# Two-component attention scores in turns on two halves of TensorE's rows, and a new order around them

## The chip, the cores and the metric

The kernel runs on one core of a Trainium2 chip. The metric is the time of one execution on the device in microseconds. Six engines matter: TensorE (PE; PEld are its weight loads), VectorE (DVE), ScalarE (ACT), GpSimd (POOL), and SyncE (SP), which issues the transfers of weights. Each works through its own list in order; semaphores hold one back until another is done.

## The reference

Two layers over 256 positions of width 1024. Each layer projects the normed input to 2832 columns and feeds three mixers: a causal convolution of width 31, a differential attention, and a gated linear attention (GLA). Their outputs go through an output projection. Then layer 0 has a dense feed-forward part and layer 1 a mixture of 8 experts; both end with a gated embedding.

```python
z = hn @ w_in[i]
(c_a, c_g, d_q, d_k, d_v, g_q, g_k, g_v, g_r, g_z) = jnp.split(z, split_at, axis=-1)
y_conv = conformer_conv(c_a, c_g, ...)          # 31 taps over 256 channels, layer norm, silu
# differential attention: 4 heads, 2 components of width 64 each, blocks of 128 queries
s = jnp.einsum('bqhcd,bkhcd->bhcqk', q_blk, k) * scale
s = jnp.where(allowed, s, -jnp.inf)
pr = jax.nn.softmax(s, axis=-1)
a = pr[:, :, 0] - lam * pr[:, :, 1]
o = jnp.einsum('bhqk,bkhv->bqhv', a, v)
y_gla = gla_mixer(g_q, g_k, g_v, g_r, g_z, ...)
h = h + jnp.concatenate([y_conv, y_diff, y_gla], axis=-1) @ w_out[i]
```

## The kernel before

Weights stream from HBM as tiles of 1 MB (128 x 2048 numbers) through a ring of six buffers `raw`. ScalarE rounds each tile to a high part `w_hi` (`split_hi`, L316), VectorE subtracts it to get the low part `w_lo` (`split_lo`, L322); each has three buffers. TensorE multiplies three products per piece (L331 to L333): high by high, high by low, low by high. A tile is 24 such products of 512 columns in most places. TensorE counts finished tiles in `tile_used`, and a split of tile c waits for tile c - 3.

The order on each engine is written out by hand, in one function per engine and stage. `in_proj` goes through six blocks of columns, two tiles ("halves") each, into PSUM banks 0 and 1 (even blocks) or 2 and 3 (odd blocks); ScalarE moves each finished block to `z`. Between tiles stand small pieces of the mixers. Block 3 brings the GLA gate, blocks 1 and 2 the queries and keys, block 4 the attention's values and block 5 the GLA's query, key and value.

The attention works on two sets of queries, t = 0 (128 queries, 128 keys) and t = 1 (128 queries, 256 keys). `scores` on TensorE (L1626) makes, for each component c and head i, a product with 64 rows of contraction: component 0 lies in partitions 0 to 63, component 1 in 64 to 127. A mask is added by a product of one row (L1638). In the profile a product of full-precision numbers stands as two passes, so four products are x8. `row_max` on VectorE (L1028) takes the maxima, `exps` on ScalarE (L603) the exponentials, `differences` on VectorE (L1039) the first component minus lambda times the second, `probs_T` transposes the result on TensorE (L1493) and copies it on ScalarE (L609), and `values` (L1656) multiplies by the values. Set 0 is made in block 4, set 1 between the two halves of block 5.

The convolution is 62 instructions on VectorE, 31 taps for each of two groups of channels (`taps`, L951). They are dealt out by hand: `TAPS_FIRST` and `TAPS_SECOND` say how many stand before and after the second weight split of each block, and the 13 left over stand in `mixer`. `mixer` has on each engine the values, the GLA's state (state products L1679, state on VectorE L1098, outputs L1687) and the scaling of the attention's outputs (L1056, low part L1068). `out_proj` on TensorE starts when both attention outputs are split, and has the mean (L1705) and the variance (L1711) of the convolution's layer norm among its products. Tiles 12 to 15 are the output projection's in layer 0, tiles 66 to 69 in layer 1; "tile 13" below stands for its second one.

## Time and profile before

| | |
|---|---|
| median of 3 runs | 1494.98 us (1493.73 to 1495.72) |
| the profiled execution | 1493.63 us |
| its span | 1491.8 us |
| mean granted TensorE clock | 0.989 |
| VectorE busy | 1187.2 us (80%) |
| ScalarE busy | 1008.9 us (68%) |
| DMA | 445.39 MB, mean 299 GB/s |

The span runs from the first to the last instruction. The granted clock is a share of 2.4 GHz: 1.00 is full, 0.50 is 1.2 GHz, and a value between is a stretch with some of each. Layer 0's attention lies at about 58 to 101 us of the span, layer 1's at about 397 to 439 us. The experts take most of the rest. A row of the timeline gives the start and the length of a run of like instructions; the length reaches to the end of the last one, which overlaps the start of the next, so that the distance of two starts is the better measure of how long something held TensorE.

### The profile page before, as it was taken

What the parts mean: (1) busy time and instruction counts of PE and PEld (TensorE: products, weight loads), DVE (VectorE), ACT (ScalarE), POOL (GpSimd) and SP (SyncE); (2) the same over time, 40 slices, a digit from 0 to 9 for tenths busy, and PEclk for the clock granted to TensorE, in tenths of its full rate; (3) what the DMA queues carried; (4) which work ended last, traced back from release to release, by engine and by line L of the source; (5) the groups of instructions that cost most, each with busy time, mean ns of one, the idle gap of its engine ahead of it and who ended that gap; (6) DMA issues with size and microseconds to landing.
All of it is one profiled execution on the core that took longest, in us unless ns stands there. A gap on an engine that the chain in (4) does not pass through costs nothing. (4 is left out here: it accounts for less than half of the span.)

```text
span 1491.8 us, 19220 instructions
## 1 busy us (share of the span) xinstructions
PE 1451.6 (97%) x6703; PEld 1197.0 (80%) x6703; DVE 1187.2 (80%) x974; ACT 1008.9 (68%) x910; POOL 23.7 (2%) x30
## 2 busy tenths in 40 slices
PE   8989999999989899999999999999999999999997
PEld 6868888877877688888888888888888888888875
DVE  6886545557877788888888888888888888888995
ACT  6656344456656677777777777777777777777765
POOL 3000000000000000000000000000000000000100
PEclk9989999999989999999999999999999999999999
DMA  9814555544514699999999999999999999999980
GB/s 352 330 57 168 199 195 174 193 169 152 190 57 170 232 371 376 368 371 371 355 371 375 377 378 369 384 338 379 376 376 373 379 350 369 375 367 381 425 322 29
DMA packets 65806, 445.39 MB, mean 299 GB/s; under 512 B 7586, under 2 KB 7784, under 8 KB 13928
## 3 DMA queue, kind: packets, MB, share of 16 engines
q1 hardware_dynamic: 60328, 431.13, 75.8%
q0 software_dynamic: 2992, 9.50, 1.6%
q10 hardware_dynamic: 2448, 4.26, 0.8%
q8 instruction: 23, 0.38, 0.1%
q14 instruction: 15, 0.12, 0.0%
HBM read 434.90 MB, written 9.96 MB: 298 GB/s over the span
## 5 line engine op out<-in xcount | busy, mean ns | idle before, releaser
L322 DVE TENSOR_TENSOR w_lo<-raw,w_hi 128x2048 fp32r<-128x2048 f32 x409 | 929.1, 2280 | 203.8 <-ACT w_hi L316 203.1
L316 ACT ACTIVATE w_hi<-raw 128x2048 fp32r<-128x2048 f32 x409 | 779.4, 1910 | 287.9 <-PE ps L333 282.8
L331 PE MATMUL ps<-w_hi,x_hi 128*128 128x512 f32 (+1 forms) x1184 | 470.0, 397 | 16.0 <-DVE w_lo L322 6.3
L333 PE MATMUL ps<-w_hi,x_lo 128*128 128x512 f32 (+1 forms) x1184 | 461.0, 389 | 0.0
L332 PE MATMUL ps<-w_lo,x_hi 128*128 128x512 f32 (+1 forms) x1184 | 460.5, 389 | 0.0
L331 PEld LDWEIGHTS ps<-w_hi,x_hi 128*128 128x128 f32 x1184 | 224.4, 189 | 65.1 <-DVE w_lo L322 10.3
L333 PEld LDWEIGHTS ps<-w_hi,x_lo 128*128 128x128 f32 x1184 | 223.9, 189 | 46.9
L332 PEld LDWEIGHTS ps<-w_lo,x_hi 128*128 128x128 f32 x1184 | 224.4, 190 | 42.9
L331 PE MATMUL ps<-w_hi,ff_hi 128*128 128x512 f32 x528 | 205.7, 389 | 1.4 <-DVE ff_lo L1234 1.4
L333 PE MATMUL ps<-w_hi,ff_lo 128*128 128x512 f32 x528 | 205.6, 389 | 0.0
L332 PE MATMUL ps<-w_lo,ff_hi 128*128 128x512 f32 x528 | 205.5, 389 | 0.0
L331 PEld LDWEIGHTS ps<-w_hi,ff_hi 128*128 128x128 f32 x528 | 99.1, 188 | 22.1 <-DVE ff_lo L1234 1.6
L333 PEld LDWEIGHTS ps<-w_hi,ff_lo 128*128 128x128 f32 x528 | 99.1, 188 | 20.6
L332 PEld LDWEIGHTS ps<-w_lo,ff_hi 128*128 128x128 f32 x528 | 99.1, 188 | 20.4
L331 PE MATMUL ps<-w_hi,xb_hi 128*128 128x512 f32 x208 | 82.1, 395 | 0.0
L333 PE MATMUL ps<-w_hi,xb_lo 128*128 128x512 f32 x208 | 81.1, 390 | 0.0
L332 PE MATMUL ps<-w_lo,xb_hi 128*128 128x512 f32 x208 | 80.9, 389 | 0.0
L808 ACT ACTIVATE z<-ps 128x512 f32<-128x512 f32 x56 | 33.4, 597 | 37.8 <-PE ps L333 37.8
L1493 PE MATMUL ps<-cst,z 128*128 128x128 f32 x340 | 50.6, 273 | 3.2 <-DVE z L1056 1.4
L1493 PEld LDWEIGHTS ps<-cst,z 128*128 128x128 f32 x340 | 40.8, 138 | 14.0 <-DVE z L1056 2.7
L951 DVE SCALAR_TENSOR_TENSOR yc<-uT,vcol,yc 128x256 f32<-128x256 f32 x120 | 49.6, 478 | 0.1
L333 PEld LDWEIGHTS ps<-w_hi,xb_lo 128*128 128x128 f32 x208 | 39.0, 188 | 8.3
(268 smaller groups left out, 780.6 us busy)
## 6 DMA issues: line engine op xcount, KB each, us to landing
raw<-moe_w_gu_d SPq DMA_DIRECT2D x224, 1024.0 KB, 6.9
raw<-moe_w_down_d SPq DMA_DIRECT2D x112, 1024.0 KB, 7.3
raw<-ffn_w_gu_d SPq DMA_DIRECT2D x22, 1024.0 KB, 4.7
raw<-w_in_d SPq DMA_DIRECT2D x18, 1024.0 KB, 4.8
raw<-ffn_w_down_d SPq DMA_DIRECT2D x11, 1024.0 KB, 4.7
raw<-w_out_d SPq DMA_DIRECT2D x8, 1024.0 KB, 6.8
raw<-ple_w_gate_d SPq DMA_DIRECT2D x8, 1024.0 KB, 4.9
y_rows<-zeros POOLq DMA_DIRECT2D x1, 4608.0 KB, 38.6
```

Source lines behind the costliest of these rows:

```text
L316: nc.scalar.activation(w_hi[:, c % SPLIT, 0:w], raw[:, c % RING, 0:w], ACT.Copy).then_inc(hi_ready, 1)
L322: nc.vector.tensor_tensor(w_lo[:, c % SPLIT, 0:w], raw[:, c % RING, 0:w], w_hi[:, c % SPLIT, 0:w].bitcast(F32), ALU.subtract).then_inc(lo_ ...
L331: nc.tensor.matmul(acc, xh, wh, start=start, stop=False)
L332: nc.tensor.matmul(acc, xh, wl, start=False, stop=False)
L333: return nc.tensor.matmul(acc, xl, wh, start=False, stop=stop)
L808: nc.scalar.activation(silu_g[:, :], ps[:, 0, :], ACT.Silu).then_inc(m_silu, 1)
L951: ins = nc.vector.scalar_tensor_tensor(out=yc[:, j, :], in0=src, scalar=w, in1=yc[:, j, :], op0=ALU.mult, op1=ALU.add)
L1493: return nc.tensor.transpose(dst, src, ident[0:n, 0:n])
```

## The change

1. `scores` goes through the heads outside and the components inside, so that neighbouring products use rows 0 to 63 and 64 to 127 of the array in turns. The mask products use 64 rows of each half instead of one row, also in turns. Both components signal their own end.
2. Set 1's scores move from between the halves of block 5 into its first half, after three of its four pieces (18 of 24 products). The transposes of set 0 move into the second half, after 18 of 24 products.
3. The differences of set 0 are kept in `z` (where the keys were) instead of `probs`, through the new function `prob`, so that set 1's exponentials need not wait for set 0's transposes.
4. On ScalarE, set 1's exponentials come right after the split of tile 12, and the split of tile 13 comes after the copy of set 0's transposes. In the mixer, the copies of set 1's transposes come first.
5. On VectorE, all 62 taps now stand in `in_proj`; the low split of tile 12 moves behind the differences of set 1, and that of tile 13 into the mixer.
6. In the output projection, the mean comes before the whole second part instead of in its middle.

```diff
-            TAPS_FIRST, TAPS_SECOND = (0, 8, 8, 4, 8, 2), (0, 10, 0, 5, 0, 4)
+            TAPS_FIRST, TAPS_SECOND = (0, 8, 8, 4, 12, 2), (0, 10, 0, 11, 7, 0)
@@ TensorE, in_proj
+                        def late_scores():
+                            pe.wait_ge(z_ready, 8 * l + Z_DONE[4])
+                            pe.wait_ge(exp_ready, 2 * HEADS * (TT * l + 1))
+                            scores(l, 1)
+
+                        between, at = None, 1
+                        if l and (b, half) == (0, 0):
+                            between = lambda: norm_T(3, 1)
+                        if b == 5:
+                            between, at = (late_scores, lambda: probs_T(l, 0))[half], 2
@@ TensorE, scores
-                for c in range(2):
-                    for i in range(HEADS):
+                for i in range(HEADS):
+                    for c in range(2):
                         nc.tensor.matmul(score(t, c, i), qT[c * DH:(c + 1) * DH, i, t * P:(t + 1) * P],
                                          kT[c * DH:(c + 1) * DH, i, 0:n], start=i % per_bank == 0, stop=False)
-
-                    for i in range(0, HEADS, per_bank):
+                for i in range(0, HEADS, per_bank):
+                    for c in range(2):
+                        rows = slice(c * DH, (c + 1) * DH)
                         bank = (6 + c) if t == 0 else (0, 6)[c] + i // 2
                         ins = nc.tensor.matmul(ps[:, bank, :].rearrange("p (i n) -> p i n", n=n)[:, :, n - CHUNK:],
-                                               cst[0:1, K_MASK:K_MASK + P],
-                                               cst[0:1, K_ONES:K_ONES + CHUNK].rearrange("p (o n) -> p o n", o=1)
-                                               .broadcast_to([1, per_bank, CHUNK]), start=False, stop=True)
+                                               cst[rows, K_MASK:K_MASK + P],
+                                               cst[rows, K_ONES:K_ONES + CHUNK].rearrange("p (o n) -> p o n", o=1)
+                                               .broadcast_to([DH, per_bank, CHUNK]), start=False, stop=True)
@@ both
+        def prob(t, c, i):
+
+            if t == 0:
+                return z[:, c, C_DK + i * P:C_DK + (i + 1) * P]
+            return probs[:, HEADS * c + i, :]
@@ ScalarE, in_proj
-                    split_hi(act, c + 3)
+                    if b < 5:
+                        split_hi(act, c + 3)
...
                     if b == 5:
 
+                        exps(l, 1)
                         act.wait_ge(rev_ready, l + 1)
...
                         probs_T(l, 0)
-                        exps(l, 1)
+                        split_hi(act, c + 3)
@@ ScalarE, mixer
+                probs_T(l, 1)
                 act.wait_ge(gqT_ready, l + 1)
...
                 o_square(l, 0)
-                probs_T(l, 1)
@@ VectorE, in_proj
-                    if b < 5:
+                    if b < 4:
                         split_lo(dve, c + 4)
...
+                    taps(l, n, n + TAPS_SECOND[b])
+                    n += TAPS_SECOND[b]
                     if b == 4:
+                        row_max(l, 1)
...
                         differences(l, 0)
...
+                    if b == 5:
+                        differences(l, 1)
+                        split_lo(dve, T_OUT[l])
@@ VectorE, mixer (six calls of taps go)
+                split_lo(dve, T_OUT[l] + 1)
                 lower_mix(l, 2, slice(6, 8), ps[:, 6, :].rearrange("p (j n) -> p j n", j=2), vcol[:, l, V_GLA:V_GLA + 1])
@@ TensorE, out_proj
-                part(1, (0,))
                 mean(l)
-                part(1, (1,))
+                part(1, (0, 1))
```

TensorE, layer 0, from the cumulative sums of the GLA's gate (L1615, L1618) to the first product of block 5's second half, before. L1633 are score products (set 1), L1638 masks, L1493 the transposes of set 0.

```order
L1615 MATMUL ps<-z,cst 128x128 [waits la_ready]
L1615 MATMUL ps<-z,cst 128x128
L1618 MATMUL ps<-cst,z 128x2 x2
L1633 MATMUL ps<-xn 128x256 [waits exp_ready,z_ready]
L1633 MATMUL ps<-xn 128x256 x3
L1638 MATMUL ps<-cst 128x2x64 x2
L1633 MATMUL ps<-xn 128x256 x4
L1638 MATMUL ps<-cst 128x2x64 x2
L1493 MATMUL ps<-cst,probs 128x128 [waits a_ready]
L1493 MATMUL ps<-cst,probs 128x128 x3
L331 MATMUL ps<-w_hi,x_hi 128x512 [waits lo_ready]
```

The same stretch now, from the first score of set 1 (L1640; masks L1646) to the cumulative sums (L1626, L1629), which the second half follows:

```order
L1640 MATMUL ps<-xn 128x256 [waits exp_ready,z_ready]
L1640 MATMUL ps<-xn 128x256 x7
L1646 MATMUL ps<-cst 128x2x64 x4
L331 MATMUL ps<-w_hi,x_hi 128x512
L332 MATMUL ps<-w_lo,x_hi 128x512
L333 MATMUL ps<-w_hi,x_lo 128x512
L331 MATMUL ps<-w_hi,x_hi 128x512
L332 MATMUL ps<-w_lo,x_hi 128x512
L333 MATMUL ps<-w_hi,x_lo 128x512
L1626 MATMUL ps<-z,cst 128x128 [waits la_ready]
L1626 MATMUL ps<-z,cst 128x128
L1629 MATMUL ps<-cst,z 128x2 x2
```

The scores are one run of eight products and four masks instead of two runs each; they stand ahead of six products and of the cumulative sums, and the transposes have gone into the second half.

ScalarE, layer 0, from the move of block 4's result to `z` (L575) through both splits, before. L561 and L563 are the GLA's decays, L609 the copy of set 0's transposes, L603 the exponentials of set 1.

```order
L575 ACTIVATE z<-ps,small 128x512 [waits tile_used]
L575 ACTIVATE z<-ps,small 128x512
L316 ACTIVATE w_hi<-raw 128x2048 [waits tile_used,raw_landed0]
L316 ACTIVATE w_hi<-raw 128x2048 [waits tile_used,raw_landed1]
L561 ACT_TABLE_LOAD
L561 ACTIVATE z<-ps 128x256 [waits rev_ready]
L563 ACTIVATE decay<-ps 128x4
L609 ACTIVATE aT<-ps 128x512 [waits aT_ready]
L603 ACTIVATE probs,row_sum<-ps,neg_max 128x256 [waits neg_max_ready]
L603 ACTIVATE probs,row_sum<-ps,neg_max 128x256 x3
```

And now, to the move of block 5's result (the second L583); L609 are the exponentials of set 1, L569 and L571 the decays, L615 the copy:

```order
L583 ACTIVATE z<-ps,small 128x512
L316 ACTIVATE w_hi<-raw 128x2048 [waits tile_used,raw_landed0]
L609 ACT_TABLE_LOAD
L609 ACTIVATE probs,row_sum<-ps,neg_max 128x256 [waits neg_max_ready]
L609 ACTIVATE probs,row_sum<-ps,neg_max 128x256 x3
L609 ACTIVATE probs,row_sum<-ps,neg_max 128x256 [waits neg_max_ready]
L609 ACTIVATE probs,row_sum<-ps,neg_max 128x256 x3
L569 ACTIVATE z<-ps 128x256 [waits rev_ready]
L571 ACTIVATE decay<-ps 128x4
L615 ACTIVATE aT<-ps 128x512 [waits aT_ready]
L316 ACTIVATE w_hi<-raw 128x2048 [waits tile_used,raw_landed1]
L583 ACTIVATE z<-ps,small 128x512 [waits tile_used]
```

The exponentials have moved ahead of the decays and the copy, and the second split (`raw_landed1`, tile 13) stands between the copy and the move of block 5's result.

VectorE, layer 0, from the second tap run of block 3 (L951) to the last low split before the differences (L322), before. L978 is the gate's bias, L1028 the maxima, L1003 the gate's logarithm.

```order
L951 SCALAR_TENSOR_TENSOR yc<-uT,vcol,yc 128x256 [waits tap_done] x5
L978 TENSOR_TENSOR z<-ps,b_gate 128x256 [waits gpre_ready]
L322 TENSOR_TENSOR w_lo<-raw,w_hi 128x2048 [waits hi_ready]
L1028 TENSOR_REDUCE neg_max<-ps 128x8 [waits scores_ready]
L951 SCALAR_TENSOR_TENSOR yc<-uT,vcol,yc 128x256 [waits tap_done] x8
L1003 SCALAR_TENSOR_TENSOR z<-z 128x256 [waits gln_ready]
L322 TENSOR_TENSOR w_lo<-raw,w_hi 128x2048 [waits hi_ready]
```

And now (taps L957, bias L984, maxima L1035, logarithm L1006):

```order
L957 SCALAR_TENSOR_TENSOR yc<-uT,vcol,yc 128x256 [waits tap_done] x11
L984 TENSOR_TENSOR z<-ps,b_gate 128x256 [waits gpre_ready]
L322 TENSOR_TENSOR w_lo<-raw,w_hi 128x2048 [waits hi_ready]
L1035 TENSOR_REDUCE neg_max<-ps 128x8 [waits scores_ready]
L957 SCALAR_TENSOR_TENSOR yc<-uT,vcol,yc 128x256 [waits tap_done] x12
L1006 SCALAR_TENSOR_TENSOR z<-z 128x256 [waits gln_ready]
L957 SCALAR_TENSOR_TENSOR yc<-uT,vcol,yc 128x256 [waits tap_done] x7
L1035 TENSOR_REDUCE neg_max<-ps 128x4 [waits scores_ready] x2
```

Eleven taps instead of five stand ahead of the bias, twelve and seven instead of eight behind the maxima; tile 12's low split has left this place, and the maxima of set 1 follow the taps.

## Rows read from the trace of the kernel before

**Rows 1.** The page: busiest groups of two engines and TensorE's share. us, mean ns, idle before.
```profile
PE 1451.6 (97%) x6703; PEld 1197.0 (80%) x6703; DVE 1187.2 (80%) x974; ACT 1008.9 (68%) x910; POOL 23.7 (2%) x30
...
L322 DVE TENSOR_TENSOR w_lo<-raw,w_hi 128x2048 fp32r<-128x2048 f32 x409 | 929.1, 2280 | 203.8 <-ACT w_hi L316 203.1
L316 ACT ACTIVATE w_hi<-raw 128x2048 fp32r<-128x2048 f32 x409 | 779.4, 1910 | 287.9 <-PE ps L333 282.8
```

**Rows 2.** Waits of the program: engine, line, releaser: us in total, times, longest.
```profile
ACT w_hi L316 <- PE ps L333: 282.8, 290, 4.8
...
PE ps L331 <- DVE x_lo L1068: 3.3, 2, 1.6
```

**Rows 3.** Windows, TensorE alone: length, busy (instructions), clock, DMA share, GB/s.
```profile
58.72:62.05 3.33, 3.33 (x21) 1.00 1.01 424
74.47:81.06 6.59, 6.59 (x26) 0.76 0.48 159
...
412.65:419.48 6.83, 6.83 (x26) 0.73 0.43 154
...
81.82:84.77 2.95, 2.95 (x9) 0.50 0.00 0
```

**Rows 4.** Order of time, TensorE, layer 0, block 5: start, us, instruction, count.
```profile
68.16 0.39 PE L331 MATMUL ps<-w_hi,x_hi 128*128 128x512 f32 x1
...
73.60 0.60 PE L1615 MATMUL ps<-z,cst 128*128 128x128 f32 x4
...
74.47 1.99 PE L1633 MATMUL ps<-xn 64*128 64x256 f32 x8
76.40 0.71 PE L1638 MATMUL ps<-cst 1*128 1x128 f32 x4
77.03 2.95 PE L1633 MATMUL ps<-xn 64*128 64x256 f32 x8
...
88.76 1.05 PE L1656 MATMUL ps<-z,aT 128*128 128x128 f32 x8
```

**Rows 5.** Order of time, TensorE's weight loads, second component of set 0.
```profile
60.43 0.96 PEld L1633 LDWEIGHTS ps<-xn 64*128 64x128 f32 x8 [0.33 <-issue]
```

**Rows 6.** Order of time, VectorE, block 4 and 5; the last row is layer 1.
```profile
58.22 2.06 DVE L951 SCALAR_TENSOR_TENSOR yc<-uT,vcol,yc 128x256 f32<-128x256 f32 x5
62.69 0.42 DVE L978 TENSOR_TENSOR z<-ps,b_gate 128x256 f32<-128x256 f32 x1 [2.41 <-PE ps L1608]
...
77.27 0.18 DVE L1035 RECIPROCAL factor<-row_sum 128x4 f32<-128x4 f32 x1
...
78.99 1.22 DVE L1028 TENSOR_REDUCE neg_max<-ps 128x4 f32<-128x1024 f32 x1
...
86.49 0.18 DVE L1035 RECIPROCAL factor<-row_sum 128x4 f32<-128x4 f32 x1 [1.11 <-ACT probs L603]
...
400.87 0.42 DVE L978 TENSOR_TENSOR z<-ps,b_gate 128x256 f32<-128x256 f32 x1 [3.22 <-PE ps L1608]
```

**Rows 7.** Order of time, ScalarE, block 5 and mixer; the last row is layer 1.
```profile
71.09 1.25 ACT L575 ACTIVATE z<-ps,small 128x512 f32<-128x512 f32 x2
...
82.70 0.47 ACT L603 ACTIVATE probs<-ps,neg_max 128x256 f32<-128x256 f32 x1
...
92.23 1.11 ACT L609 ACTIVATE aT<-ps 128x512 f32<-128x512 f32 x2
...
409.26 1.25 ACT L575 ACTIVATE z<-ps,small 128x512 f32<-128x512 f32 x2
```

**Rows 8.** Order of time, TensorE, mixer, output projection, layer 1's values; then a window, all engines.
```profile
91.47 1.98 PE L1679 MATMUL ps<-z,kx_half 128*128 128x256 f32 x8 [0.56 <-DVE kx_half L1082]
...
108.21 0.58 PE L331 MATMUL ps<-w_hi,x_hi 128*128 128x512 f32 x1
...
426.94 1.05 PE L1656 MATMUL ps<-z,aT 128*128 128x128 f32 x8
...
101.26:105.70 4.44, 4.44 (x12) 3.45 (x13) 4.37 (x11) 0.00 (x0) 0.00 (x0) 0.62 0.02 4
```

More of the change, by code:

```diff
@@ L602, in exps @@
                         m = HEADS * c + i
-                        nc.scalar.activation(probs[:, m, 0:n], score(t, c, i), ACT.Exp, bias=neg_max[:, t, m:m + 1],
+                        nc.scalar.activation(prob(t, c, i), score(t, c, i), ACT.Exp, bias=neg_max[:, t, m:m + 1],
                                              accum_out=row_sum[:, t, m:m + 1]).then_inc(exp_ready, 1)
@@ L980, in in_proj @@
                                                 ALU.add).then_inc(gbias_ready, 1)
[L981 to L983 removed]
+                    if b < 5:
+                        split_lo(dve, c + 3)
                     if b == 0:
@@ L997, in in_proj @@
                     n += TAPS_FIRST[b]
-                    if b == 5:
-                        differences(l, 1)
                     if b == 4:
@@ L1014, in in_proj @@
                         differences(l, 0)
-                    taps(l, n, n + TAPS_SECOND[b])
-                    n += TAPS_SECOND[b]
-                return n
+                    if b == 5:
+                        differences(l, 1)
+                        split_lo(dve, T_OUT[l])
+                assert n == 2 * TAPS
             def row_max(l, t):
@@ L1074, in lower_o, with mixer @@
                           vcol[:, l, V_SUB:V_SUB + 1], slice(t * P, (t + 1) * P))
-            def mixer(l, n):
+            def mixer(l):
                 dve.wait_ge(gexp_ready, 2 * l + 2)
@@ L1084, in mixer @@
                 o_sums(l, 0)
-                taps(l, n, n + 2)
-                n += 2
                 for c in range(4):
@@ L1106, in mixer @@
                         o_sums(l, 1)
-                taps(l, n, n + 1)
                 o_scale(l, 1)
-                taps(l, n + 1, n + 2)
                 lower_o(l, 0, 0)
@@ L1115, in mixer @@
                 lower_o(l, 1, 1)
-                taps(l, n + 2, n + 4)
                 dve.wait_ge(gstd_ready, l + 1)
@@ L1123, in mixer @@
                                         ALU.mult).then_inc(gon_ready, 1)
-                taps(l, n + 4, 2 * TAPS)
+                split_lo(dve, T_OUT[l] + 1)
                 lower_mix(l, 2, slice(6, 8), ps[:, 6, :].rearrange("p (j n) -> p j n", j=2), vcol[:, l, V_GLA:V_GLA + 1])
@@ L1219, in _ @@
                     norm_rstd(3)
-                mixer(l, in_proj(l))
+                in_proj(l)
+                mixer(l)
                 out_proj(l)
@@ L1561, in in_proj @@
                             x_ready(q, 1)
-                        columns(T_IN[l] + 2 * b + half, None, 2 * (b % 2), c1 - c0, half, lambda k: x_parts(q, k),
-                                (lambda: norm_T(3, 1)) if l and b == 0 and half == 0 else None)
+                        def late_scores():
[7 more added lines that the diff above has]
+                            between, at = (late_scores, lambda: probs_T(l, 0))[half], 2
+                        columns(T_IN[l] + 2 * b + half, None, 2 * (b % 2), c1 - c0, half, lambda k: x_parts(q, k), between, at=at)
                         if (l, b, half) == (0, 1, 0):
```

21 lines of the change are left out of this document (6 added, 15 removed).

## The prediction

> **What bounds the kernel now.** I read the page first, then the waits of the whole program, then the order of time around the attention of each layer. TensorE is the bound: it is busy 97% of the span [rows 1]. The waits say the same from the other side: ScalarE's largest wait, 282.8 us, is for TensorE to release weight buffers, and the longest that TensorE waits for the mixer's inputs is 3.3 us in both layers together [rows 2]. So time taken from TensorE, or from a wait in front of it, should move everything behind it by as much. It is to be had in two places per layer: block 5 of the input projection with the scores amid it, and the mixer, where TensorE waits for VectorE.
>
> The windows put a price on the scores [rows 3]. Set 0 takes 3.33 us. Set 1 takes 6.59 us in layer 0 and 6.83 in layer 1, at a mean granted clock of 0.76 and 0.73. The clock falls from 2.4 to 1.2 GHz while the second component's products run, and stays low afterwards: 81.82 to 84.77 us is at 0.50, and dense products there run at half their rate. The timeline splits set 1 [rows 4]: the first component's four products are eight passes, from 74.47 to 76.40 (1.93 us), its masks take until 77.03 (0.63). The second component's same passes take 4.03 us, from 77.03 to 81.06.
>
> **The change, part by part.**
>
> *Set 1 of the scores.* The passes are as many as before, 16 for products and 8 for masks, now with the components in turns on array rows 0 to 63 and 64 to 127. Nothing in the trace before shows two halves at work together, so I take two bounds. If nothing overlaps, it is twice the first component at full clock: 2 x (1.93 + 0.63) = 5.1 us. If the halves run wholly beside each other, it is one component: 2.6 us. Between them stands the rate of weight loads: eight loads of a score group take 0.96 us [rows 5], 0.12 each, so 24 are 2.9 us one by one. I take 2.8, near this row, since a product pass takes 0.24 us (1.93/8), twice a load.
>
> A change of row group has a price in the trace: after the masks, which use one array row, the weight loads stand idle 0.33 us with no releaser but issue [rows 5]. The Trainium skill (TensorEngine Tiling (Array Packing), Key Properties) says that a change of the tiling mode, not of the tile alone, drains TensorE, and that tiles of one mode load and multiply in parallel. The row of the masks agrees with the first half; no row shows the second. By this rule the new masks, 64 rows high like the products, cost no drain, and set 1 comes to the 2.6 end.
>
> *Set 0.* Between 1.7 (half) and 3.33 us by the same bounds; I take 2.3. None of this second reaches the end in layer 0. The gate bias on VectorE started at 62.69 after 2.41 us idle waiting for TensorE [rows 6], but six more taps now stand ahead of it (five took 2.06, starts 0.40 apart, so six are 2.4) and it starts at 62.65. In layer 1 VectorE had 3.22 us idle, so it starts at 400.05 instead of 400.87: 0.8 gained. The maxima of set 0, the exponentials and ScalarE's move of block 4 hang on it, in an order that is unchanged.
>
> *The new wait.* Set 1 now stands ahead of the last six products of the first half of block 5. It writes banks 0 and 1, so it waits until ScalarE has moved block 4's result out: that began at 71.09 and took 1.25 us [rows 7]. Before, TensorE came to set 1 at 74.47, and the wait was covered. Now it is there at 62.59 - 1.05 + 5.44 (24 products, 68.16 to 73.60 [rows 4]) + 4.08 (18 products) = 71.1, and waits until 72.34. Behind it stand six products and the gate's cumulative sums. In layer 1 it is 409.26 + 1.25 - 0.8 = 409.7.
>
> *From there to the end of block 5,* layer 0: 72.34 + 2.8 (set 1) + 1.36 (six products) + 0.87 (cumulative sums, 73.60 to 74.47) + 4.08 (18 products) + 0.76 (transposes of set 0's weights, 81.06 to 81.82) + 1.36 = 83.6, before it was 88.76 [rows 4]: 5.2 earlier. This is at full clock throughout, as dense products now come between the sparse parts; if it falls as before, up to 1.7 comes back. Layer 1: 409.7 + 11.2 = 420.9 against 426.94, where the values started [rows 8]: 6.0. VectorE is not late: maxima from 75.2, two of 1.23; 0.9 of small work in layer 0 alone; differences 1.7 (77.27 to 78.99 [rows 6]): done at 80.3, needed at 81.5. The exponentials of set 1 start 1.2 us after set 1 ends, at 76.4, and take 3.8 (82.70 [rows 7] to 86.49 less VectorE's start-up [rows 6]): done at 80.2, so the differences of set 1, behind two taps, are there at 83.1, needed at 84.6.
>
> *Mixer.* Thirteen taps (0.40 each, 5.2 us) leave VectorE's mixer, a weight split of 2.28 us enters it. The late thing is now ScalarE: it copies set 0's transposes (0.6, until 82.8), then splits tile 13 (1910 ns [rows 1]) before it may move block 5's result out (1.25), until 86.0; then the two copies (1.11 [rows 7]) and the query's (0.4), so the state products start at 87.4 instead of 91.47 [rows 8]: 4.1. From there to the output projection, at 101.26, it took 9.79 us; four of the taps, 1.6 us, stood in VectorE's chain, but part of that only turns into waits for ScalarE's squares. I take 0.9 off. So the output projection starts 5.0 earlier in layer 0, and by the same sum 5.9 in layer 1.
>
> *Output projection.* The mean now comes ahead of twelve products in one piece rather than between two sixes, one change between kinds of product less: the first product after such a change is recorded at 0.58 us rather than 0.39 [rows 8]. I count 0.3 per layer with the hole ahead of the variance. Tile 13's low part is split only after the gated output (97.9), done at 100.1; the mean ends at about 100.1 at full clock: nothing lost. Twelve products take 4.44 us at a clock of 0.62 [rows 8], against 12 x 0.227 = 2.7 at full: 1.7 are lost there now. A mixer with fewer holes may keep the clock; I count 0.5 per layer, with 0 and 1.7 as the ends.
>
> **Sum.** 5.0 + 5.9 + 2 x 0.3 + 2 x 0.5 = 12.5 us, off the profiled execution's own 1493.63 (span 1491.8, 1.8 around it): 1481.1. The median of the runs shown lies 1.35 higher; I add it: 1482.5.
>
> **Rivals.**
>
> *The halves do not overlap.* For it: no row shows matrix products of two row groups at once. Set 1 is then 5.1, 2.3 lost per layer, and over 5 us of waiting and half-height products can bring the clock down again, as it did within set 1 in both layers; I count half of 1.7 per layer. 12.5 - 4.6 - 1.7 = 6.2: 1488.8. Against it: a weight load takes half the time of a pass, so loads alone would not stop two halves.
>
> *Every change of half costs what a change of row group costs now.* This one ends slower. Its place is both sets: 12 changes in set 1, 10 in set 0, each about 0.33 us [rows 5]. Set 1 is 5.1 + 4.0 = 9.1, set 0 is 3.3 + 3.3, which puts the gate bias and with it block 4's result 2.6 later. In layer 0 block 5 ends at 72.34 + 2.6 + 9.1 + 8.4 = 92.4, 3.7 late; layer 1 is 2.9 late. Less the 1.0 won behind each, 4.6 lost, more with the clock low: 1499.5. It decides from about 0.28 us per change, where set 1 reaches 8.4 us. Against it: both halves are 64 rows high, and no load within a group has such a hole.
>
> *The clock stays full in every place.* Then the output projection gives 1.7 per layer, not 0.5: 14.9, so 1480.
>
> *ScalarE's new order makes a longer wait in the mixer.* Tile 13's split stands ahead of block 5's result and the copies ahead of the query's. If these do not find the gaps that I give them, 2 us more per layer: 8.5, so 1486.5.
>
> **How the numbers follow.** The forecast as summed has 0.48, no overlap 0.22, full clock 0.12, a longer wait in the mixer 0.12, a cost per change of half 0.06. The range of eight in ten goes from 1478 to 1490.5: below, set 1 at 2.6 and full clock (15.3 off, 1479.7) and the runs' own spread of 1 us; above, no overlap with the clock low in both sets. About 0.2%, 3 us, is what a measurement of this kernel tells from no change. Faster by more: all but the slow rival and the worst of no overlap and of the mixer wait, 0.84. Within: 0.10. Slower: 0.06.
>
> **What would show it.** Set 1 from first to last pass in about 2.8 us, with passes of the two components starting less than 0.12 us apart; TensorE waiting for block 4's result ahead of it, about 1.2 us in layer 0, less in layer 1; clock 1.00 over the whole of block 5; block 5 ending 5 to 6 us earlier, the state products 4 to 5; VectorE waiting for ScalarE in the mixer where it ran taps. The prediction is wrong if set 1 takes over 4 us, if the clock falls within block 5, or if the output projection starts less than 4 us earlier per layer.

## The result, and the profile after

| | before | after |
|---|---|---|
| median | 1495.32 us (1493.73 to 1495.72, 4 runs) | 1477.19 us (1476.08 to 1479.35, 4 runs) |
| the profiled execution, its span | 1493.63, 1491.8 us | 1476.08, 1474.3 us |
| mean granted clock | 0.989 | 0.997 |

The ratio is 0.9882 (95% interval 0.9867 to 0.9897): faster, by 18.1 us (1.2%). Measured again beside other kernels (experiment 12) it took 1479.03 us (median of 4, ratio 0.9894, 0.9877 to 0.9910), 16.6 less than the kernel before. The forecast was 1482.5, range 1478 to 1490.5: the direction was right, the gain was forecast too small, and the first median lies 0.8 us below the range.

The first view is the page. Its busy row stands beside that of [rows 1], and the row of the granted clock shows 9 in every slice, where before two of the forty were at 8 (the second fence).

```profile
span 1474.3 us, 19220 instructions
...
PE 1432.0 (97%) x6703; PEld 1183.5 (80%) x6703; DVE 1187.0 (81%) x974; ACT 1007.7 (68%) x910; POOL 23.7 (2%) x30
...
PEclk9999999999999999999999999999999999999999
```

```profile
PEclk9989999999989999999999999999999999999999
```

TensorE issues as many instructions as before and is busy 19.6 us less; VectorE and ScalarE do the same work. So the gain is in how fast TensorE's own instructions went, or how far they ran side by side. The order of time shows where: TensorE in block 5 and the mixer of layer 0 (start, duration, instruction, count, wait ahead of it).

```profile
72.32 2.00 PE L1640 MATMUL ps<-xn 64*128 64x256 f32 x16 [1.57 <-ACT z L583]
74.15 0.61 PE L1646 MATMUL ps<-cst 64*128 64x128 f32 x8
74.69 0.50 PE L331 MATMUL ps<-w_hi,x_hi 128*128 128x512 f32 x1
...
83.05 1.05 PE L1664 MATMUL ps<-z,aT 128*128 128x128 f32 x8
...
86.80 1.97 PE L1686 MATMUL ps<-z,kx_half 128*128 128x256 f32 x8 [0.90 <-ACT gqT L637]
...
92.45 1.08 PE L1694 MATMUL ps<-state,gqT 128*64 128x256 f32 x8 [1.46 <-DVE state L1102]
```

Set 1, 6.59 us in [rows 3], takes 2.37 (72.32 to 74.69). Sixteen product passes of both components end 2.00 us after the first starts, where eight passes of one component took 1.99 [rows 4]: two halves of the array run beside each other at no cost. The weight loads do the same. Those of set 0, which no long pass holds back, show it best: 16 loads take 0.97 us where [rows 5] has 0.96 for eight of one component. Set 0's loads in layer 0, then set 1's:

```profile
58.77 0.97 PEld L1640 LDWEIGHTS ps<-xn 64*128 64x128 f32 x16 [0.22 <-issue]
...
72.32 1.60 PEld L1640 LDWEIGHTS ps<-xn 64*128 64x128 f32 x16 [1.99 <-ACT z L583]
73.94 0.63 PEld L1646 LDWEIGHTS ps<-cst 64*128 64x128 f32 x8
```

The waits of TensorE over the whole program (in total, times, longest) show the new one (L1640), and that the old one at the output projection (L331) is nearly unchanged: 3.1 us, 3.3 in [rows 2].

```profile
PE ps L331 <- DVE x_lo L1074: 3.1, 2, 1.6
PE ps L1694 <- DVE state L1102: 2.9, 2, 1.5
...
PE ps L1640 <- ACT z L583: 2.3, 2, 1.6
...
PE ps L1686 <- ACT gqT L637: 1.8, 2, 0.9
```

The last view is windows of TensorE (length, busy and count, granted clock, DMA share, GB/s): set 1, the rest of block 5 and the start of the output projection in layer 0, set 1 and output projection in layer 1, and the only stretch of low clock between the start and the last few microseconds.

```profile
72.32:74.69 2.37, 2.37 (x24) 1.00 0.00 0
74.69:83.05 8.36, 8.36 (x44) 1.00 0.00 0
95.69:103.30 7.61, 7.61 (x37) 1.00 0.32 118
402.12:404.49 2.37, 2.37 (x25) 1.00 0.00 0
425.43:433.01 7.58, 7.58 (x36) 1.00 0.35 125
465.10:468.50 3.40, 3.40 (x18) 0.50 0.15 54
```

**The places, before and after.** Each number is the start of an instruction in the order of time of the two profiles. "After the variance" is the first product behind the variance in the output projection, "layer 1" its first transposes of the gate, where set 0 begins.

| start of | before | after | earlier by | forecast |
|---|---|---|---|---|
| values of block 5, layer 0 | 88.76 | 83.05 | 5.7 | 5.2 |
| state products, layer 0 | 91.47 | 86.80 | 4.7 | 4.1 |
| output projection, layer 0 | 101.26 | 95.69 | 5.6 | 5.0 |
| after the variance, layer 0 | 110.78 | 103.30 | 7.5 | 5.8 |
| layer 1 | 396.58 | 389.08 | 7.5 | 5.8 |
| output projection, layer 1 | 439.44 | 425.43 | 14.0 | 11.7 |
| after the variance, layer 1 | 448.94 | 433.01 | 15.9 | 12.5 |
| end of the span | 1491.8 | 1474.3 | 17.5 | 12.5 |

The last 1.6 us came behind the attention: before, two stretches of low clock of 3.4 us lie among routing and experts (480.7 to 484.1, 511.4 to 514.8), after, one. Experiment 12 shows that their number differs between executions of one kernel, so these 1.6 us can't be put down to the change.

### The profile page after: what moved, and what is told of

Read it like the earlier page. It is cut to its first block and busy times, and to the rows that moved or that the text cites. A ratio compares the mean times of both kernels' runs of the same rounds, so it can differ in the third digit from the quotient of the medians.

```text
span 1474.3 us, 19220 instructions
## 1 busy us (share of the span) xinstructions
PE 1432.0 (97%) x6703; PEld 1183.5 (80%) x6703; DVE 1187.0 (81%) x974; ACT 1007.7 (68%) x910; POOL 23.7 (2%) x30
## 5 line engine op out<-in xcount | busy, mean ns | idle before, releaser
L322 DVE TENSOR_TENSOR w_lo<-raw,w_hi 128x2048 fp32r<-128x2048 f32 x409 | 929.0, 2280 | 198.1 <-ACT w_hi L316 197.4
L331 PE MATMUL ps<-w_hi,x_hi 128*128 128x512 f32 (+1 forms) x1184 | 467.3, 395 | 15.3 <-DVE w_lo L322 6.3
L331 PEld LDWEIGHTS ps<-w_hi,x_hi 128*128 128x128 f32 x1184 | 222.4, 188 | 63.9 <-DVE w_lo L322 10.5
L331 PE MATMUL ps<-w_hi,ff_hi 128*128 128x512 f32 x528 | 205.6, 389 | 1.4 <-DVE ff_lo L1236 1.4
L331 PEld LDWEIGHTS ps<-w_hi,ff_hi 128*128 128x128 f32 x528 | 99.1, 188 | 22.1 <-DVE ff_lo L1236 1.7
L331 PE MATMUL ps<-w_hi,xb_hi 128*128 128x512 f32 x208 | 82.1, 395 | 0.0
L957 DVE SCALAR_TENSOR_TENSOR yc<-uT,vcol,yc 128x256 f32<-128x256 f32 x120 | 48.8, 477 | 0.1
```

The lines of the kernel that those rows point to most:

```text
L322: nc.vector.tensor_tensor(w_lo[:, c % SPLIT, 0:w], raw[:, c % RING, 0:w], w_hi[:, c % SPLIT, 0:w].bitcast(F32), ALU.subtract).then_inc(lo_ ...
L331: nc.tensor.matmul(acc, xh, wh, start=start, stop=False)
L957: ins = nc.vector.scalar_tensor_tensor(out=yc[:, j, :], in0=src, scalar=w, in1=yc[:, j, :], op0=ALU.mult, op1=ALU.add)
```

## The experiments

All times are medians; the kernel before, run again beside each group of kernels, took 1495.5 to 1495.8 us. Because the low stretches among the experts differ between executions of one kernel (the last experiment), a kernel's effect is read at two places before them: how much earlier than before layer 1 begins with set 0's scores (396.89 before; the changed kernel 389.40), and how much earlier the first product after the variance of layer 1 comes (448.94; 433.01). The first difference is layer 0's gain, the second less the first is layer 1's. They are read from one profile of each kernel; the changed kernel's two profiles give 7.5 and 7.4, 8.4 and 8.4.

| kernel | time | ratio (95%) | gain, layer 0 / 1 |
|---|---|---|---|
| changed | 1477.19 | 0.9882 (0.9867 to 0.9897) | 7.5 / 8.4 |
| old order, masks of 64 rows | 1483.63 | 0.9924 (0.9908 to 0.9941) | 4.6 / 5.3 |
| old order, new scores | 1483.12 | 0.9912 (0.9896 to 0.9929) | 5.5 / 6.4 |
| new order, old scores | 1488.88 | 0.9951 (0.9935 to 0.9968) | 1.6 / 3.1 |
| new order, 64 rows, one component after the other | 1482.20 | 0.9905 (0.9889 to 0.9922) | 5.6 / 6.5 |
| new order, in turns, masks of one row | 1480.51, one run | | 6.8 / 7.7 |
| new order, mean in its old place | 1480.20 | 0.9897 (0.9881 to 0.9914) | 6.5 / 7.5 |
| new order, old taps | 1483.92 | 0.9925 (0.9905 to 0.9944) | 5.7 / 5.4 |
| new order, set 1 between the halves | 1481.53 | 0.9911 (0.9894 to 0.9929) | 5.9 / 6.7 |

**1. The old order with the new scores** (label b_halves).

```diff
-                for c in range(2):
-                    for i in range(HEADS):
+                for i in range(HEADS):
+                    for c in range(2):
...
-                                               cst[0:1, K_MASK:K_MASK + P],
+                                               cst[rows, K_MASK:K_MASK + P],
```

> The kernel before, with the scores alone changed: components in turns on the two halves of the rows, masks 64 rows high. My account (halves work side by side wherever they stand): set 0 from 3.3 to 1.6 us, set 1 from 6.6 and 6.8 to about 2.4, per layer 1.7 + 4.2 less on TensorE, and the slow clock in block 5 (1.4 us of slower products per layer) gone: block 5 ends about 7 us earlier in layer 0 if VectorE and ScalarE keep up, the waits for the weights of set 0 taking back 1 to 3 of it; total 8 to 12 us faster than the kernel before, 1484 to 1487. The rival (the new order is what pays, the halves only fit into it): 3 us or less faster, since TensorE then waits for VectorE's differences of set 0 between the halves of block 5.

Measured: 12.7 us faster than before, two thirds of the whole and a little more than the 8 to 12 expected. No low clock in block 5 or at the output projection. The wait that was expected between the halves is there: with the scores done sooner, TensorE waits for set 0's differences, in layer 0 and layer 1.

```profile
77.20 0.66 PE L1493 MATMUL ps<-cst,probs 128*128 128x128 f32 x4 [2.02 <-DVE probs L1039]
...
408.97 0.66 PE L1493 MATMUL ps<-cst,probs 128*128 128x128 f32 x4 [1.11 <-DVE probs L1039]
```

But this edit holds two things, turns and masks; experiment 5 parts them.

**2. The new order with the components one after the other,** masks of 64 rows (label a_serial).

```diff
-                for i in range(HEADS):
-                    for c in range(2):
+                for c in range(2):
+                    for i in range(HEADS):
...
-                for i in range(0, HEADS, per_bank):
-                    for c in range(2):
+                    for i in range(0, HEADS, per_bank):
```

> The changed kernel with one component after the other again (masks 64 rows high, all else as changed). My account: set 1 takes 4.5 us instead of 2.4 (16 product passes at 0.213, 8 mask passes at 0.11), and after 1.6 us of waiting the clock falls again in block 5 of at least one layer; 1.6 x 2 = 4 us slower at full clock, 6 to 8 with the clock low: 1481 to 1485. The rival (the order pays, the halves do not): within 2 us of the changed kernel, 1479 or less.

Measured: set 1 in 4.20 us, neither 5.1 as in the forecast's rival nor 4.5 as expected here, and the clock, which was expected to fall in block 5, did not. Window rows of this kernel: set 1 in both layers, then the rest of block 5.

```profile
72.45:76.65 4.20, 4.20 (x24) 1.00 0.00 0
404.06:408.26 4.20, 4.20 (x26) 1.00 0.00 0
76.65:84.96 8.31, 8.31 (x43) 1.00 0.00 0
```

So the turns are worth 1.83 us (4.20 - 2.37) in set 1, and 1.9 us per layer at the places of the table. That is 3.9 of the 15.9.

**3. The new order, in turns, masks of one row** (label a_onerow), one run only.

```diff
-                                               cst[rows, K_MASK:K_MASK + P],
+                                               cst[0:1, K_MASK:K_MASK + P],
```

> The changed kernel with masks of one row again, products in turns. If a change of row group costs a drain as the trace before suggested, one drain of about 0.1 to 0.3 us before and after the masks of each set, and the masks of the two components no longer run side by side: set 1 from 2.4 to about 3.2 us, set 0 from 1.6 to about 2.4; 1.5 to 2 us slower over both layers. If the drain does not exist and masks are only limited by their own passes: 0.5 us a set.

Measured: set 1 in 3.01 us (72.36 to 75.37), 0.64 more; 0.7 us per layer. Set 0 takes 2.06 instead of 1.52, which the start of set 1 does not feel in either layer. The weight loads show the hole of [rows 5] again, once:

```profile
74.29 0.96 PEld L1645 LDWEIGHTS ps<-cst 1*128 1x128 f32 x8 [0.33 <-issue]
```

The clock stayed full through both blocks 5 here too. So with masks of one row, the turns alone are worth 5.2 and 4.6 us per layer against the new order with the old scores (experiment 6), where the clock fell.

**4. The old kernel with six idle products ahead of the output projection's wait** (label b_fill), against the low clock there.

```diff
+                idle_products(6, 5)
                 pe.wait_ge(mixlo_ready, 4 * l + 2)
```

> The kernel before with six products of zeros on TensorE in the hole of 1.65 us ahead of each output projection (into bank 5, unused there); nothing else. If the clock falls there because of the holes, it now stays at full: the first twelve products take 2.8 us instead of 4.44 in each layer, 1.6 us faster per layer, 3.2 in all: 1491.5 to 1492.5. The rival (the fall comes from the sparse mixer before it, or products of zeros do not count): no change in time, clock still 0.5 after the start of the output projection.

Measured: 1494.28, ratio 0.9988 (0.9974 to 1.0003): inconclusive as a time. Its profile has no low clock at either output projection, but two other stretches came (399.3 to 402.8 and 488.1 to 494.9). It does give a size: with the clock full, output projection to after the variance in layer 1 takes 8.48 us (439.86 to 448.34), against 9.50 before. Its first twelve products take 2.87 us instead of 4.43, but the whole stage is only 1.0 us shorter, not 1.6: 0.54 comes back at the mean, where TensorE now waits for VectorE's taps. The mean still stands in its old place here.

```profile
444.99 1.13 PE L1705 MATMUL ps<-yc,cst 128*128 128x256 f32 x4 [0.26 <-DVE yc L951]
```

**5. The old kernel with masks of 64 rows and nothing else** (label b_mask64).

```diff
                     for i in range(0, HEADS, per_bank):
+                        rows = slice(c * DH, (c + 1) * DH)
...
-                                               cst[0:1, K_MASK:K_MASK + P],
+                                               cst[rows, K_MASK:K_MASK + P],
```

> The kernel before with masks of 64 rows, in the half of the array that the products of their component use; component after component, order as before. Theory A (halves in turns is what shortens the sparse part and keeps the clock): set 1 takes about 4.2 us plus what a low clock adds, the clock still falls in block 5 and at the output projection, and the gain is 0.6 to 1 us per layer and set: 1492 to 1494. Theory B (the one-row masks and the drains beside them bring the clock down): no stretch of low clock in block 5, set 1 4.2 us, 3 to 5 us per layer faster: 1486 to 1489.

Measured: 12.0 us faster, more than theory B allowed, with a few changed lines. Windows of this kernel: set 1 (the second row is layer 1) and layer 1's output projection.

```profile
73.65:78.09 4.44, 4.28 (x26) 1.00 0.24 59
...
407.18:411.38 4.20, 4.20 (x25) 1.00 0.25 62
430.64:439.12 8.48, 8.15 (x36) 1.00 0.00 0
```

The order of time of TensorE in this kernel shows how the second component's products no longer wait for the first one's masks:

```profile
73.65 1.99 PE L1633 MATMUL ps<-xn 64*128 64x256 f32 x8
75.48 0.27 PE L1639 MATMUL ps<-cst 64*128 64x128 f32 x1
75.49 0.48 PE L1633 MATMUL ps<-xn 64*128 64x256 f32 x1
75.59 0.38 PE L1639 MATMUL ps<-cst 64*128 64x128 f32 x2
```

A product of the other half starts at 75.49, 0.01 us behind the first mask pass. The masks of one row stood between 76.40 and 77.03 alone [rows 4]. That is why set 1 in series takes 4.2 us here: 3.66 for two components' products (twice 1.83), with the first one's masks beside the second one's products, and 0.54 for the last masks. The Trainium skill (TensorEngine Tiling (Array Packing), Key Properties) has matrix products in different tiles of one mode run in parallel and a change of mode drain the array. These rows agree with the first: passes of the two halves start 0.01 us apart. The second fits the one-row masks, if those count as a mode of their own: they take 0.64 us more (experiment 3).

With the masks alone the clock is full in both blocks 5 and at both output projections. Of layer 1's 5.3 us, 1.0 is the clock at the output projection (experiment 4). Set 1 gives 2.6 (6.83 to 4.20), part drains and part clock, and the rest is set 0 and the products behind set 1, which ran at 0.50 in [rows 3].

Against this kernel the turns of experiment 1 add only 1.0 and 1.1 us per layer, since the wait for set 0's differences takes the rest, and the medians (1483.63 and 1483.12) are not told apart.

**6. The new order with the old scores** (label a_oldscores): the edits of 2 and 3 together.

```diff
-                for i in range(HEADS):
-                    for c in range(2):
+                for c in range(2):
+                    for i in range(HEADS):
...
-                                               cst[rows, K_MASK:K_MASK + P],
+                                               cst[0:1, K_MASK:K_MASK + P],
```

> The changed kernel with the scores written as before: component after component, masks of one row; the new order of everything stays. Theory A (length of the sparse part with changes of row group brings the clock down in block 5): set 1 takes 5.1 us at full clock if it stays up, and 6.6 with the clock falling after it, as before; block 5 then loses 1.7 us per layer more than with 64-row masks in series, whose time was 1482.2: 1485 to 1487. Theory B (the old place between the halves, with cumulative sums and transposes next to it, brought the clock down, not the scores themselves): full clock in block 5, set 1 near 5.0 us, 0.8 us per layer slower than 1482.2: 1484.

Measured: 1488.88, slower than either theory. Windows of set 1 and what follows it, layer 0 and layer 1, and of a stretch behind set 0:

```profile
73.94:79.06 5.12, 5.12 (x26) 1.00 0.00 0
79.06:82.90 3.84, 3.84 (x15) 0.56 0.00 0
408.96:414.07 5.11, 5.11 (x25) 1.00 0.00 0
414.07:417.40 3.33, 3.33 (x10) 0.50 0.00 0
62.50:65.90 3.40, 3.40 (x10) 0.50 0.43 181
```

Set 1 costs 5.1 us at full clock, as computed, and the clock falls right behind it, in the new place too: theory A, and dense products next to it do not prevent that. Whether it is the length of the sparse part or the one-row masks in it stays open: 64-row masks change both. In layer 0 it also fell behind set 0. Against experiment 2, which differs by the mask rows alone, 4.0 us in layer 0 and 3.4 in layer 1 are lost. The output projections ran at full clock (7.6 us in layer 1, 436.59 to 444.20), so the fall there does not follow from one in block 5.

**7. The mean back in its old place** (label a_mean).

```diff
-                mean(l)
-                part(1, (0, 1))
+                part(1, (0,))
+                mean(l)
+                part(1, (1,))
```

> The changed kernel with the mean of the convolution's layer norm back between the two sixes of products of the output projection. The prediction counted 0.3 us per layer for its new place. Theory A (one change between kinds of product less): the stretch from the projection's first product to the first after the variance goes from 7.6 to 7.9 us; 1477.8. Theory B (the place is free): within 0.1 us per layer, 1477.2. Theory C (the mean's later place lets VectorE's part between mean and variance come late, and the hole lowers the clock as before): 8.5 us or more per layer, 1479 to 1481.

Measured: theory C's size without its clock: 1480.20, and 1.0 us per layer. The projection to after the variance takes 8.51 us in layer 1 (426.50 to 435.01) at full clock, against 7.58. Three rows of it show why:

```profile
430.26 0.50 PE L331 MATMUL ps<-w_hi,x_hi 128*128 128x512 f32 x1 [0.30 <-DVE w_lo L322]
...
434.23 1.13 PE L1718 MATMUL ps<-ysq,cst 128*128 128x256 f32 x4
...
435.01 0.58 PE L331 MATMUL ps<-w_hi,x_hi 128*128 128x512 f32 x1
```

With the six products first, TensorE needs tile 13's low part 0.54 us before VectorE has it (the mean would have covered that), and there are only six products between mean and variance, which leaves 0.22 us idle ahead of the variance (434.23 is 0.45 behind the last product's start, where 0.23 is a product's step). The other 0.2 is the extra change between kinds of product. The new place pays by giving VectorE's two pieces of work cover. The forecast counted the change and the hole ahead of the variance, not the wait for tile 13.

**8. The old taps in the new order** (label a_taps): thirteen back in the mixer.

```diff
-            TAPS_FIRST, TAPS_SECOND = (0, 8, 8, 4, 12, 2), (0, 10, 0, 11, 7, 0)
+            TAPS_FIRST, TAPS_SECOND = (0, 8, 8, 4, 8, 2), (0, 10, 0, 5, 4, 0)
...
+                taps(l, n + 4, 2 * TAPS)
                 split_lo(dve, T_OUT[l] + 1)
```

> The changed kernel with the convolution's taps as they were: thirteen of them back in VectorE's mixer instead of in blocks 4 and 5. Theory A (the prediction: taps in the mixer delay VectorE's state and gated output by 0.9 us per layer): the gated-output products and the output projection start 0.5 to 1.5 us later per layer, 1478.5 to 1480. Theory B (the taps only fill VectorE's waits for ScalarE, whose order sets the mixer): no more than 0.3 us per layer, 1477.2 to 1477.8. If six more taps ahead of the gate bias are what delays block 4's result, then without them that comes sooner and set 1 starts up to 1.5 us sooner: 1475 to 1477.

Measured: 1483.92, more than both theories. Two things act against each other. Without six taps ahead of the gate bias, layer 0's set 1 starts at 70.42 instead of 72.32, and the output projection of layer 0 at 94.18 instead of 95.69. All of it and more is lost again in the output projection, which in layer 1 takes 10.85 us (426.94 to 437.79) instead of 7.58, at full clock, because VectorE's last taps, mean's input and tile 13 come late:

```profile
432.06 1.13 PE L1717 MATMUL ps<-yc,cst 128*128 128x256 f32 x4 [1.64 <-DVE yc L957]
434.26 0.50 PE L331 MATMUL ps<-w_hi,x_hi 128*128 128x512 f32 x1 [1.07 <-DVE w_lo L322]
```

In the mixer itself the taps cost 0.4 us, from the state products to the output projection (9.33 in both layers against 8.89 and 8.88), not 0.9. Most of their price comes one stage later, where tile 13's split stands behind them. In layer 0 the clock also fell there (94.9 to 98.4).

**9. Set 1 between the halves of block 5 again,** in turns (label a_between).

```diff
-                            between, at = (late_scores, lambda: probs_T(l, 0))[half], 2
+                            between, at = (None, lambda: probs_T(l, 0))[half], 2
...
                             ins.then_inc(rev_ready, 1)
+                            late_scores()
```

> The changed kernel with set 1 of the scores back between the halves of block 5 (behind the last six products of the first half), its halves still in turns. Theory A (the new place pays by hiding the chain scores, softmax, transposes, and costs a wait of 1.6 us for block 4's result): here the wait ahead of the scores goes (they start near 73.7 instead of 72.32) and block 5 ends at the same time or up to 1.6 us sooner, but the exponentials of set 1 come 1.4 us later, so the transposes of set 1 may wait up to 1 us: net 0 to 1 us per layer faster, 1475.2 to 1477.2. Theory B (only work that lies behind the scores pays for the place): the differences of set 1 are then late for the transposes, the state products start 0.5 to 1.5 us later per layer, 1478.2 to 1480.2. The clock is expected full in block 5 by both.

Measured: 1481.53. In layer 1, from the start of set 0 to the state products takes 27.17 us, against 27.15 in the changed kernel: as a place for set 1, the two are worth nearly the same (in layer 0 27.8 against 28.0). What differs is the clock, low in the state products and values of both layers:

```profile
87.90:91.30 3.40, 3.40 (x15) 0.50 0.59 248
419.00:422.40 3.40, 3.40 (x13) 0.51 0.64 267
```

The places of the table are 1.6 and 1.8 us late, which is each layer's half-speed stretch of 3.4 us (1.7). Neither theory had it. Why the clock falls there, some 12 us behind a set 1 of only 2.4 us, isn't shown.

**10. ScalarE's split of tile 13 moved out of the way** (label a_split), and **11. both of ScalarE's late steps moved** (label a_best).

```diff
                         probs_T(l, 0)
-                        split_hi(act, c + 3)
...
+                split_hi(act, T_OUT[l] + 1)
```

> The changed kernel with ScalarE's split of weight tile 13 moved from ahead of block 5's result in the mixer to behind the square root of the gated output's variance. Theory A (ScalarE's queue sets the mixer's start): the result of block 5 is moved out about 1.1 us sooner, from 83.1 instead of 84.15 us, the state products start near 85.7 instead of 86.80 in layer 0, and as much in layer 1; 2.2 us in all, so 1475.0. Theory B (another input of the state products is nearly as late, VectorE's or the query's): they start less than 0.4 us sooner and the time stays within 0.8 us of the changed kernel's 1477.2. If the split in its new place delays the variance's root or the weights of tile 13, the output projection starts or runs later by up to 1.9 us per layer and the time is above 1477.

The second kernel has this edit and moves the logarithm too:

```diff
                         exps(l, 0)
-                        nc.scalar.activation(g_abs[:, :, :], g_abs[:, :, :], ACT.Ln, bias=1.0).then_inc(gln_ready, 1)
...
+                    if b == 4:
+                        nc.scalar.activation(g_abs[:, :, :], g_abs[:, :, :], ACT.Ln, bias=1.0).then_inc(gln_ready, 1)
...
-            TAPS_FIRST, TAPS_SECOND = (0, 8, 8, 4, 12, 2), (0, 10, 0, 11, 7, 0)
+            TAPS_FIRST, TAPS_SECOND = (0, 8, 8, 4, 17, 2), (0, 10, 0, 11, 2, 0)
```

> The changed kernel with two edits: ScalarE's split of tile 13 behind the root of the variance, and ScalarE's logarithm of the gate behind the move of block 4's result, so that TensorE does not wait for that move ahead of set 1 (five taps of block 5 go to block 4 to fit). Theory A (ScalarE's queue sets both waits): set 1 starts near 71.0 instead of 72.32 and at 401.3 instead of 402.1, the state products start 2.2 us sooner in layer 0 and 1.8 in layer 1, 4 us in all: 1473.2. Theory B (a wait removed at the scores comes back as TensorE waiting for the exponentials or for the gate's cumulative sums): half of that or less, 1475 to 1477.

Measured, the split alone: 1477.74 (0.9885, 0.9863 to 0.9907), not told apart from the changed kernel. Its state products start only 0.2 us sooner, for the next thing is late at once, the query's copy:

```profile
86.59 1.75 PE L1686 MATMUL ps<-z,kx_half 128*128 128x256 f32 x7 [1.32 <-ACT gqT L636]
```

With the logarithm behind block 4's result as well: 1476.56 (0.9874, 0.9856 to 0.9891), the fastest median of all, but not told apart from 1477.19 and 1479.03. Set 1 starts at 70.66 instead of 72.32. Layer 1 is 1.0 us shorter than in the changed kernel; layer 0 is 0.4 longer, since its clock fell in the state products (85.9 to 89.4 at 0.51). Theory B in both: one wait replaced another.

**12. The changed kernel once more** (label after_again).

> The changed kernel once more, for its spread and the places of low clock in a second profiled execution. Theory A (which stretches among routing and experts run at low clock differs between executions of one program): starts of the attention's parts agree within 0.5 us with the first profile up to 425.4, the stretches of low clock after 460 differ, and the time varies by 2 to 3 us with the mean granted clock, around 1477.5. Theory B (the program sets them): the same single stretch at 465 and a span within 0.5 us of 1474.3.

Measured: 1479.03, and theory A. All starts up to 433 lie within 0.2 us of the first profile, but three stretches of low clock stand among the experts instead of one:

```profile
463.40:470.20 6.80, 5.16 (x24) 0.50 0.24 80
473.60:477.00 3.40, 3.40 (x8) 0.51 0.00 0
```

The span is 1476.1, 1.8 us longer.

## Why the forecast came out too small

- **Set 1 of the scores: 2.8, measured 2.37 in both layers.** The step that missed is the bound by weight loads one after the other. Loads of two halves run beside each other as the products do, so it is one component: 1.83 for products and 0.54 for masks. That is less than the forecast's lower bound of 2.6 too, for the 1.93 and 0.63 behind it are those of a component with one-row masks. 0.4 us per layer. Set 0 took 1.52, forecast 2.3, which doesn't reach the end in layer 0, as said.
- **The new wait: as forecast.** TensorE started set 1 at 72.32 (forecast 72.34), after 1.57 us of waiting (1.2); in layer 1 after 0.74.
- **Block 5 and mixer.** 8.36 us follow set 1 in block 5 (forecast 8.43), at full clock. State products 86.80 (87.4), with the wait for ScalarE's query copy that was named. From there 0.90 us off (0.9), though by another way than said: the taps were 0.4 of it (experiment 8), and the old order with 64-row masks has 9.31 us there instead of 9.79 in layer 0 without moving any tap. The output projection starts 5.6 and 6.5 earlier, forecast 5.0 and 5.9, which is set 1 and 0.2 of small steps.
- **The output projection is the step that failed most.** Forecast 0.3 for the mean and 0.5 for the clock; the stage went from 9.50 to 7.58, 1.9 per layer, so 1.1 more than counted. How it divides depends on which edit is taken first. With the mean in its old place, the full clock gives 1.0 (experiment 4), and the mean's move at full clock then 0.9 (experiment 7), because it covers tile 13 and the variance's input. The other way round, with the taps already moved, is an estimate from the same rows, and no run has it: before, at the low clock, nothing waited at the mean, so moving it would have saved the change between kinds (0.2) and the hole ahead of the variance (0.2), and the full clock the other 1.5. Either way the clock's term of 0.5 was the one clearly too small, by half or by two thirds: the clock did not fall there at all.
- **The end.** 2 x 0.6 + 2 x 1.1 = 3.4 beside the 12.5: 15.9, the gain measured at the last place ahead of the routing. Another 1.6 us of the span came with one low stretch fewer among the experts, in the fastest execution of the four. The range's low end rested on 15.3 for the change and 1 us for the runs' spread. The change alone was above the 15.3; that the median then fell below 1478 is in part luck of the low stretches, since the same kernel measured again had 1479.03, inside the range.
- **The rivals.** "The halves do not overlap" fell, and its price too: in series set 1 takes 4.2, not 5.1, because masks of 64 rows cost less, and such a kernel is at 1482.2, not 1488.8. (1488.88 is what the new order takes with masks of one row in series, experiment 6.) "Every change of half costs" fell: pairs have no hole. "The clock stays full in every place" is what happened up to the routing, and its sum of 14.9 was the nearest to 15.9. "A longer wait in the mixer" didn't come.
- **What the forecast didn't see at all:** what the mask's rows are worth by themselves. It used the 64-row masks for a sentence on the 2.6 end. Alone, they give 12.0 of the 18 us, and 9.8 of the 15.9 at the places. In layer 1, 1.8 of their 5.3 is shorter sets at full clock (0.9 in each); most of the other 3.4 goes with the clock that stayed up.

Masks and turns do in part the same thing. In the new order, against one-row masks in series (1.6 and 3.1 per layer), 64-row masks alone give 4.0 and 3.4, turns alone 5.2 and 4.6, and both 5.9 and 5.3: either keeps the clock up in block 5, and the second then adds only its own shorter passes. Turns with one-row masks in the old order were not run.

Turns and order, on the other hand, need each other. Given masks of 64 rows in the old order (4.6 and 5.3 per layer), the turns alone add 1.0 and 1.1, the order alone 1.0 and 1.2, and both 2.9 and 3.2. In the old place TensorE waits for set 0's differences with the time that the turns save (2.0 and 1.1 us, experiment 1); in the new place that wait is gone.

What stays open: why the clock fell at the output projection before. With 64-row masks the mixer has the same waits as before (1.65 us ahead of the output projection in both, 9.3 against 9.6 us from the state products) and the clock stays up; with old scores and new order it fell in block 5 and stayed up at the output projection; with the new order and the old taps it fell there in layer 0 alone. No run here parts these.

## What to carry to other kernels

Look for small products that use fewer rows of the array than their neighbours: here padding one-row products to their neighbours' 64 rows (a few lines, as many passes) gave two thirds of what a large rewrite gave. Ask of each edit what it adds once the others are there: with turns, the same padding was worth 0.7 us per layer. When TensorE is the bound, price a moved piece of its work by what it covers on the other engines, not by its own duration. And compare variants at landmarks ahead of the parts whose clock varies between executions, since 2 us of noise hide edits of 1 us.

## What was not expected of the hardware

- Passes and weight loads on rows 0 to 63 and 64 to 127 run fully beside each other: sixteen passes in 2.00 us where eight took 1.99, sixteen loads in 0.97 where eight took 0.96.
- Four passes of one-row masks among 64-row products cost 0.63 us [rows 4], and nothing runs beside them; at such a change the weight loads have a hole of 0.33 us. Four of 64 rows cost 0.54 at the end of set 1 and nothing where products of the other half follow.
- In block 5, TensorE's clock fell from 2.4 to 1.2 GHz within or right behind set 1 in both layers of all three profiles that have it in series with one-row masks (5.1 us at full clock), and in none of those with 64-row masks or turns, though it fell later in three of these, in the state products or the output projection. With six idle products ahead of the output projection, the one profile had no low clock there, two more low stretches elsewhere, and no gain that could be measured.
